# A layer of two token groups on eight cores: the context on two cores, the latent grid on six of unequal width

**Trace summary.** How to read it: one execution, slowest core, us unless ns; L and a number is a source line. 1 busy time by engine, 2 the same in 40 slices (tenths; PEclk the granted TensorE clock), 3 DMA queues, 4 the chain that set the end, 5 groups by cost and what they waited for, 6 DMA issues and landing times.

```text
span 848.4 us, 7629 instructions; the slowest of 8 cores (838.5 to 848.4 us)
## 1 busy us (share of the span) xinstructions
PE 625.4 (74%) x2268; PEld 317.6 (37%) x2268; DVE 500.3 (59%) x1189; ACT 281.2 (33%) x800; POOL 296.2 (35%) x272
## 2 busy tenths in 40 slices
PE   1499988769788787877767777778878656666774
PEld 0468877544243333322222222367755201011110
DVE  3723692827575676767666544442844566657745
ACT  1210231324343343534343433411322343424333
POOL 4100093143334343444434352200751443334430
PEclk9988999798999999999999999987978775556576
DMA  8999999999999999999999999999999999999994
GB/s 269 334 342 344 339 320 338 326 319 341 344 339 323 336 335 335 332 340 337 333 332 332 332 324 331 308 334 344 291 341 332 295 344 339 340 327 341 346 325 178
DMA packets 43035, 277.05 MB, mean 327 GB/s; under 512 B 8689, under 2 KB 8817, under 8 KB 9714
## 3 DMA queue, kind: packets, MB, share of 16 engines
q0 software_dynamic: 29152, 177.77, 61.8%
q1 hardware_dynamic: 13408, 96.74, 34.1%
q10 hardware_dynamic: 434, 2.06, 0.8%
HBM read 304.57 MB, written 1.31 MB: 361 GB/s over the span
## 4 chain that ended last, share of the span: by engine, by line
DMA 50%; PE 27%; DVE 9%; issue 5%; ACT 5%; POOL 2%; another core or an unknown queue 1%; SPq 1%; POOLq 0%; DVEq 0%; PEldq 0%; ACTq 0%
DMA gring_mix<-in_uv_dram,idx 24%; DMA gring<-in_uv_dram,idx 20%; PE ps L550 8%; PE ps L721 8%; DMA wring<-in_ada_t_dram 4%; PE ps L679 3%; PE ps L648 2%; DVE wring L931 2%; DMA wring<-in_in_t_dram 2%; PE ps L579 2%; DVE gring L1162 2%; DVE gring_mix L1162 1%; ACT diag L896 1%; ACT wgt L892 1%
## 5 line engine op out<-in xcount | busy, mean ns | idle before, releaser
L721 PE MATMUL ps<-gring,diag 128*128 128x512 f32 (+1 forms) x480 | 234.3, 752 | 88.5 <-ACT diag L896 88.4
L1162 DVE CUSTOM_DVE_ANT_0 gring<-gring,h 128x1024 f32<-128x1024 f32 x120 | 147.4, 1229 | 136.8 <-DMA gring<-in_uv_dram,idx 136.7
L479 POOL DMA_INDIRECT gring<-in_uv_dram,idx x120 | 136.4, 1137 | 215.0 <-PE ps L721 168.7
L721 PE MATMUL ps<-gring_mix,diag 128*128 128x512 f32 (+1 forms) x288 | 132.7, 721 | 50.7 <-ACT diag L896 49.9
L721 PEld LDWEIGHTS ps<-gring,diag 128*128 128x128 f32 (+1 forms) x480 | 68.3, 194 | 250.6 <-ACT diag L896 200.3
L931 DVE CUSTOM_DVE_ANT_0 wring<-wring,c_b 128x1024 f32<-128x1024 f32 x96 | 116.2, 1238 | 53.6 <-DMA wring<-in_ada_t_dram 53.1
L890 ACT ACTIVATE act_h<-hid 128x1 f32<-128x1 f32 x192 | 38.9, 203 | 305.5 <-DVE hid L1162 305.3
L1162 DVE CUSTOM_DVE_ANT_0 gring_mix<-gring_mix,h 128x1024 f32<-128x1024 f32 x72 | 88.3, 1226 | 63.7 <-DMA gring_mix<-in_uv_dram,idx 63.5
L479 POOL DMA_INDIRECT gring_mix<-in_uv_dram,idx x72 | 82.8, 1150 | 109.7 <-PE ps L721 101.4
L721 PEld LDWEIGHTS ps<-gring_mix,diag 128*128 128x128 f32 (+1 forms) x288 | 39.7, 187 | 138.3 <-ACT diag L896 110.3
L550 PE MATMUL ps<-hT,wring 128*128 128x128 f32 (+4 forms) x512 | 79.1, 313 | 4.4 <-DMA wring<-in_in_t_dram 1.9
(11 more groups left out here) (151 smaller groups left out, 560.2 us busy)
## 6 DMA issues: line engine op xcount, KB each, us to landing
wring<-in_ada_t_dram SPq DMA_DIRECT2D x48, 1024.0 KB, 14.1
wring<-in_in_t_dram SPq DMA_DIRECT2D x20, 1024.0 KB, 23.3
wring<-in_q_t_dram SPq DMA_DIRECT2D x16, 1024.0 KB, 11.4
wring<-in_out_t_dram SPq DMA_DIRECT2D x8, 1024.0 KB, 12.3
sk<-in_sk_t_dram POOLq DMA_DIRECT2D x2, 1024.0 KB, 15.8
gring<-in_uv_dram,idx POOLq DMA_INDIRECT x120, 16.4
gring_mix<-in_uv_dram,idx POOLq DMA_INDIRECT x72, 16.5
xs<-in_x_n_dram ACTq DMA_DIRECT2D x1, 1024.0 KB, 16.6
```

The costliest lines, as they stand in the source:

```text
L479: pool.indirect_dma_start(slot(R)[0:NROW[l]], None, uv, bass.IndirectOffsetOnAxis(ap=idx[0:NROW[l], r:r + 1], axis=0), bounds_check=DEPTH ...
L721: last = mm(sums(l, half), diag[0:n_row, R % DIAGS, 0:n_own], slot(R)[0:n_row, D + half * 512:D + (half + 1) * 512], start=r == 0, stop=r ...
L1162: V.tensor_tensor_reduce(slot(R)[0:n_row, 0:D], slot(R)[0:n_row, 0:D], h2[0:n_row], 1.0, 0.0, ALU.mult, ALU.add, hid[0:n_row, r:r + 1]).th ...
```

**Old kernel.**

| | before |
|---|---|
| median of 3 runs | 846.26 us (844.21 to 846.72) |
| profiled execution, own time | 850.25 us |
| span of its slowest core (core 7) | 848.4 us |
| spans of cores 0, 2, 4 (context) | 846.8, 846.6, 842.6 us |
| spans of cores 1, 3, 5 (12 columns) | 838.5, 842.3, 840.5 us |
| spans of cores 6, 7 (14 columns) | 842.5, 848.4 us |
| core 7: PE, DVE, ACT, POOL busy | 74%, 59%, 33%, 35% |
| core 7: the chain of work that ended last | DMA 50%, PE 27%, DVE 9% |
| core 7: of it, waits for gathered expert rows | 44% |

**Reference program.**

```python
def _layer(x, mods, params, attend):
    ...
    h = _rmsnorm(x, g1) * (1 + sc1) + sh1
    a_in, a_b, a_c, p_in, q, k, v = jnp.split(h @ w_in_l, IN_SPLITS, axis=-1)
    y_attn, ctx_kv = attend(q, k, v)
    ...
    x = x + gt1 * (y @ w_out_l)
    h = _rmsnorm(x, g2) * (1 + sc2) + sh2
    x = x + gt2 * _peer(h, wq_l, sk_l, u_l, v_l)
...
    def _chunk(args):                      # in _peer
        xc, ec, gc = args
        h = jax.nn.gelu(jnp.einsum('tkd,td->tk', u[ec], xc))
        return jnp.einsum('tk,tkd->td', gc * h, v[ec])
```

**Patch.** The context goes to two cores, 0 and 4, with 64 own tokens each in layer 1 (`CTX_OWN` is 128 / 2). The latent grid goes to six: 13 columns on cores 2, 3, 6 and 7, and 6 columns on cores 1 and 5. The program is the same; only the data of each core differ. `row_order` still treats the cores behind a context core (now 1 and 5) in its own way.

```diff
 NCORES = 8
-CTX_AT = (0, 2, 4)
-COLUMNS = {6: (0, 14), 1: (14, 12), 3: (26, 12), 5: (38, 12), 7: (50, 14)}
+CTX_AT = (0, 4)
+COLUMNS = {2: (0, 13), 3: (13, 13), 1: (26, 6), 5: (32, 6), 6: (38, 13), 7: (51, 13)}
 CTX_OWN = -(-TCTX // len(CTX_AT))
```

**Forecast.** The prediction took DMA on cores 0 and 4 to set the end: +58 us for 22 MB, -12, -15 and about -5, net +26, gave 872 us, rounded down to 870, range 846 to 890.

**Outcome.** Change in run time: -0.98%.

| | before | after |
|---|---|---|
| median | 846.15 us | 837.7 us (836.57 to 838.92, 4 runs) |
| ratio after to before | | 0.9902 (95% interval 0.9885 to 0.9918) |
| spans of cores 0 and 1 | 846.8, 838.5 us | 834.8, 806.4 us |
| spans of cores 2 and 3 | 846.6, 842.3 us | 820.4, 829.0 us |
| spans of cores 4 and 5 | 842.6, 840.5 us | 832.4, 804.3 us |

The change makes the kernel 1.0% faster; the forecast was 2.8% slower. In the profiled execution cores 0 and 6 now end together, 0.2 us apart; over the four runs the last to end was core 0, 4 or 3.

The account below looks back on a forecast made before the run.

Parts of the forecast that it names:

- Its frame: Where the change acts, a core is bound by its DMA; core 0 fetches 22 MB more; a lighter neighbour hands over some bandwidth.
- a core by itself stays near 378: Core 0 beside a falling neighbour: 378 GB/s, pricing the new 22 MB in layer 1 at +58 us.
- The sum for core 0: Core 0's four terms, +58, -12, -15 and about -5 us: net +26 us, to 872 us.
- The layer-0 gather at 360 GB/s: Core 0's layer-0 gather of 134 MB at 360 GB/s in place of 349: -12 us.
- The layer-1 terms: Core 0's layer-1 gather at 378 GB/s: +58 us for 22 MB new, -15 us for 45 MB already fetched.
- The weights between the gathers: Core 0's weights between its layer-0 and layer-1 gathers: about -5 us.
- come out level: Cores 2, 3, 6 and 7 were to be level, at 8.4 MB less than core 7 had.
- The strongest way to the other side: Neighbours share one limit; core 0 alone goes well beyond 378 GB/s; 13-column cores end at 821 us; faster overall 0.11.

**Why the prediction was wrong.**

The prediction said 870 us, slower, because a context core fetches 22 MB more; the change measured 837.7 us beside 846.15, 1.0% faster. Its frame held: where the change acts a core is bound by its DMA (core 0's layer-0 gather runs at a DMA share of 1.00 before and after), cores 0 and 4 do move 22 to 23 MB more (core 0 306.39 MB in place of 284.38), and a lighter neighbour hands bandwidth over. The sizes of the hand-over were wrong.

- **The step that failed: "a core by itself stays near 378" GB/s.** That figure, which priced the new 22 MB, was the mean of the 15 us in which core 1 fell from about 320 GB/s to nothing, and it was taken for a ceiling. The ceiling is 421: core 0 drew 421 GB/s beside a neighbour at 159 after the change, and 421 beside a neighbour at 1 where the neighbours' expert rows were left out. The sum for core 0 came to +26 us and its span changed by -12.0; of these 38 us, 26.5 lie in the layer-0 gather and 20.5 in the layer-1 gather, both put too slow, and the weights between them took 9.4 back.

The trace of the kernel before already showed it. Windows of core 0 and then of core 1 (the last two columns are the DMA share and GB/s), first in the layer-1 gather, then at its end in steps of 4 us:

```profile
740.00:760.00 20.00, 12.59 (x40) 2.33 (x37) 17.43 (x43) 10.96 (x33) 14.79 (x9) 0.87 0.96 334
...
812.00:816.00 4.00, 3.85 (x25) 2.12 (x24) 3.14 (x7) 2.61 (x10) 3.10 (x3) 1.00 1.01 334
...
820.00:824.00 4.00, 2.85 (x14) 0.51 (x10) 2.52 (x5) 1.57 (x7) 3.39 (x3) 1.00 1.01 371
...
824.00:828.00 4.00, 2.16 (x8) 0.40 (x8) 2.74 (x5) 1.91 (x7) 3.29 (x3) 1.00 1.01 422
```

```profile
740.00:760.00 20.00, 13.96 (x34) 2.00 (x32) 12.40 (x34) 6.81 (x24) 10.13 (x8) 0.59 0.77 317
...
812.00:816.00 4.00, 3.50 (x8) 0.41 (x7) 2.47 (x4) 1.05 (x4) 0.22 (x1) 0.50 0.77 320
...
820.00:824.00 4.00, 2.26 (x6) 0.28 (x4) 1.93 (x4) 1.56 (x6) 0.00 (x0) 0.72 0.70 291
...
824.00:828.00 4.00, 3.29 (x8) 0.59 (x8) 2.30 (x3) 0.99 (x4) 0.00 (x0) 0.50 0.11 47
```

In the middle of that gather the two drew 334 and 317 GB/s. At its end core 0 got 334 beside 320, 371 beside 291 and 422 beside 47: the mean of 378 mixes a core that shares with a core that is nearly alone.

- **The layer-0 gather at 360 GB/s was mis-sized too.** It ran at 394, and took 346.1 us in place of 384.6: -38.5 us where -12 was forecast. The rows of before held the number that was missed: 349 and 324 GB/s make 673, and the same sum stands in the layer-0 gather of every pair (668 to 673 before, 667 to 675 after the change). What one core does not take of about 672 GB/s, the other gets, up to 421.
- **The neighbour drew less than was forecast, and did not finish early.** Core 1 was put at 300 GB/s in layer 0 and expected to be done before most of core 0's layer-1 gather; it moved 277 in layer 0 and 159 in layer 1, and ended at 806 us. `row_order` packs the rows that core 1 needs into as few of the 16 groups of 8 rows as possible, 11 groups for 84 rows and 6 for 48, and its DMA shares of 0.69 and 0.40 are close to 11/16 and 6/16. So its rounds stay long although they are small, by an estimate from the rates: 84 x 8 KB at 277 GB/s and 48 x 8 KB at 159 GB/s are both about 2.48 us, as long as core 0's own 128 x 8 KB at 421 (2.49 us). With those rows spread over all groups, same bytes, core 1 drew 318 GB/s in layer 0 and core 0 fell to 346; core 0 then ended 2 to 3% later than in the kernel before (873.9 to 884.3 us beside 857.7 on the same chip), near the 2.8% that was forecast. So with the spread the change would have been slower, as predicted; the packing, which the prediction did not price, is what turned it.
- **The layer-1 terms.** Together they were put at +43 us (58 for the new bytes, -15 for the old ones); the layer-1 gathers of core 0 grew by 22.5 us, from 130.3 to 152.8. The weights between the gathers were put at -5 and measured +4.4.
- **The other cores.** Cores 2, 3, 6 and 7 were said to come out level, at 8.4 MB less than core 7 had. That counted rows beyond the edge of the grid: it holds for core 7, but cores 3 and 6 move 276.0 MB, only 1.05 MB less than the 277.05 that core 7 moved before. What they gain goes with the sum of a pair: cores 6 and 7 went from 553.05 to 544.66 MB, 12.5 us at 672 GB/s, and the later of the two ended 13.8 us earlier (848.4 to 834.6).

The main cause of the measured outcome: the 22 MB were paid with bandwidth that core 1 leaves to core 0, 394 GB/s in the layer-0 gather in place of 349, and 421 in the layer-1 gather in place of about 335. Without that relief (the kernel before with 64 context tokens on each of its three context cores, neighbours still at 12 columns) the same 22 to 23 MB make the kernel 5.3% slower. Cores 0 and 1 together move 28.3 MB less (523.70 in place of 551.99), which would be 42 us at 672 GB/s; core 0 gained only 12, in part because in layer 1 the two draw no more than 580 together. The gain stops at 1% because two bounds now meet: core 0 is at its 421 in layer 1 (with the neighbour's expert rows left out its layer-1 gathers still took 152.4 us, beside 152.8), and cores 3 and 6 share about 672 with an almost equal neighbour. Cutting the rows of cores 2, 3, 6 and 7 by 4 and 8 a round left the time at 847.0 us beside 847.52 for the changed kernel; adding a column to each (4 to 8 rows a round) raised it to 877.08.

The strongest way to the other side that the prediction named, one limit for two neighbours with the end passing to the 13-column cores, was nearer, but 821 us was too low: it had no ceiling of the core, so cores 0 and 4 still hold the end, and it used the wrong row count for cores 3 and 6.

On this, the Trainium skill (HBM Reference, Specifications (TRN2)) says that the two cores of a pair share one memory's bandwidth, put at about 716 GB/s, and that one core streaming alone goes well above half of it. The traces agree on the sharing, with 667 to 675 GB/s for the sum of each pair in the layer-0 gather after the change. The Trainium skill (Perfetto Trace Analysis, Roofline) also bounds a core that is active alone by its 16 DMA engines, at about 435 GB/s in all; the trace shows such a bound at 421, and the measured figure is the one that holds here.

**What to carry to other kernels.**

Add the GB/s of neighbouring cores over the same stretch before you price a move of bytes between them: if the sums agree across pairs and the split does not, the limit belongs to the pair. Bytes added to one core are then paid by what its neighbour draws less at the same time, not by what it moves less in all, and only until the core reaches its own ceiling. A mean over a stretch in which the neighbour falls is no ceiling; cut the stretch finer, and look for a rate that stays while the neighbour goes on falling. Count rows from the bytes of each core's trace, not from a formula: edge cores may fetch fewer.

**What the runs showed of the hardware.**

- A DMA share of 1.00 stood beside anything from 346 to 421 GB/s on the same core, by what its neighbour drew (318 and 159 GB/s): the share does not show how much a core gets.
- Two limits were seen: 421 GB/s for one core (beside 159 and beside 1 GB/s of its neighbour), and a sum for two neighbours that both gather 8 KB rows in layer 0: 667 to 675 GB/s on the chip of the comparison, 664 to 673 and 656 to 664 on the two others.
- How rows are dealt to the groups sets how much bandwidth a core draws, at equal bytes: 84 rows a round drew 277 GB/s at a DMA share of 0.69 when packed, and 318 at 0.96 when spread.
